# One program of 256-token halves, with layer 1's modulation and context scan issued between layer 0's expert slots

**Trace summary.** One profiled execution on the slowest core, in us unless ns is written; L12 is line 12 of the kernel. 1 busy time (PEld: TensorE's weight loads), 2 busy tenths in 40 slices (PEclk: granted clock), 3 DMA queues, 4 the chain that ended last, 5 costly groups with the idle time before them and its releaser, 6 DMA issues. The chain is left out here.

```text
span 4072.0 us, 31924 instructions
## 1 busy us (share of the span) xinstructions
PE 2920.3 (72%) x8852; PEld 1434.6 (35%) x8852; DVE 1815.4 (45%) x4318; ACT 695.0 (17%) x1532; POOL 1886.4 (46%) x1695
## 2 busy tenths in 40 slices
PE   8896979791666666766666677886969616666767
PEld 1446934341222222222222223254966502222223
DVE  1334420206756656566555541135241185566541
ACT  0224420101111111111111111023510101111111
POOL 0002300003777777777777774000500067777774
PEclk9897989895889989999998999997989859899899
DMA  7200031115999999999999997620031379999997
GB/s 274 94 30 1 1 127 52 72 42 182 327 336 341 352 341 349 357 343 353 347 351 338 356 366 272 242 98 9 1 127 64 112 273 339 349 361 356 352 366 260
DMA packets 287011, 948.09 MB, mean 233 GB/s; under 512 B 30097, under 2 KB 31121, under 8 KB 286361
## 3 DMA queue, kind: packets, MB, share of 16 engines
q0 software_dynamic: 221184, 805.40, 53.9%
q1 hardware_dynamic: 65696, 141.22, 9.6%
HBM read 945.40 MB, written 1.11 MB: 232 GB/s over the span
## 5 line engine op out<-in xcount | busy, mean ns | idle before, releaser
L1312 PE MATMUL bank<-exp_V,exp_dg 128*128 128x512 f32 x3072 | 1543.9, 641 | 879.4 <-DMA exp_V<-in_peer_v,exp_idv 352.0
L1312 PEld LDWEIGHTS bank<-exp_V,exp_dg 128*128 128x128 f32 x3072 | 577.4, 202 | 1844.6 <-issue 1666.7
L1246 DVE CUSTOM_DVE_ANT_0 exp_U<-exp_U,exp_hc 128x1024 f32<-128x1024 f32 x768 | 920.5, 1225 | 624.1 <-DMA exp_U<-in_peer_u,exp_idu 497.9
L1143 POOL DMA_INDIRECT exp_V<-in_peer_v,exp_idv x768 | 879.9, 1146 | 325.5 <-issue 185.0
L1135 POOL DMA_INDIRECT exp_U<-in_peer_u,exp_idu x768 | 857.6, 1117 | 271.3 <-issue 213.2
L1289 ACT ACTIVATE exp_dg<-cst,exp_wt 128x128 f32<-128x128 f32 x768 | 276.4, 395 | 1037.4 <-PE bank L1312 657.8
L397 PE MATMUL bank<-hT,inp_w 128*128 128x512 f32 (+1 forms) x640 | 238.4, 536 | 15.0 <-ACT hT L290 15.0
L992 POOL MEMSET qry_eps<- 128x1 f32 x2 | 0.2, 99 | 506.8 <-POOLq L132 506.8
L469 POOL TENSOR_TENSOR dn_ml<-dn_MT,dn_lvl 128x512 f32<-128x512 f32 x96 | 122.2, 1274 | 241.8 <-DVE dn_R L594 158.0
L219 PE MATMUL bank<-mod_w,mod_sT 128*2 128x512 f32 x384 | 168.6, 602 | 29.5 <-DMA mod_w<-in_w_mod 29.5
L1037 PE MATMUL bank<-qry_h2T,qry_wq 128*128 128x512 f32 (+1 forms) x512 | 170.9, 498 | 6.5 <-ACT qry_h2T L1004 6.5
(11 more groups left out here) (204 smaller groups left out, 2646.4 us busy)
## 6 DMA issues: line engine op xcount, KB each, us to landing
mod_w<-in_w_mod SPq DMA_DIRECT2D x24, 2048.0 KB
...
exp_U<-in_peer_u,exp_idu POOLq DMA_INDIRECT x768
exp_V<-in_peer_v,exp_idv POOLq DMA_INDIRECT x768
...
```

What stands on the lines that cost most here:

```text
L1143: pool.indirect_dma_start(out=V[:, k % VR, :], out_offset=None, in_=v_tab, in_offset=bass.IndirectOffsetOnAxis(ap=idv[:, 1 - par, k:k + 1] ...
L1246: dve.tensor_tensor_reduce(U[:, k % UR, :], U[:, k % UR, :], hc[:], 1.0, 0.0, ALU.mult, ALU.add, a[:, k:k + 1]).then_inc(u_used, 1)
L1312: mm = pe.matmul(acc[half][:], dg[:, k % DR, :], V[:, k % VR, half * BANK:(half + 1) * BANK], start=(k == 0), stop=(k == PAIR - 1))
```

**Timings so far.**

| | us |
|---|---|
| median of 3 runs | 3956.53 (3954.08 to 3957.29) |
| span of the profiled execution | 4072.0 |
| PE busy | 2920.3 (72%) |
| POOL busy | 1886.4 (46%) |
| DVE busy | 1815.4 (45%) |
| ACT busy | 695.0 (17%) |
| DMA engines, mean share that q0 (gathers) took | 53.9% |

**Reference program.**

```python
def hybrid_layer(x, xc, mod, modc, w_in, ..., update_ctx):
    sh1, sc1, gt1, sh2, sc2, gt2 = jnp.split(mod, 6, axis=-1)
    qkv, z, pin, b_raw, a_raw, gd, gp = split_columns(modulate(rmsnorm(x, norm_mix), sh1, sc1) @ w_in)
    qkv_c, z_c, ... = split_columns(modulate(rmsnorm(xc, norm_mix), csh1, csc1) @ w_in)
    o_lat, o_ctx = bidirectional_delta(dn_inputs(qkv, ...), dn_inputs(qkv_c, ...))   # context state seeds the latent scan
    y_dn, y_pool = dn_output(o_lat, z, dn_out_norm), multiscale_pool(pin, pool_w, pool_scale, rows)
    x = x + gt1 * (sigmoid(gd) * (y_dn @ w_up_dn) + sigmoid(gp) * (y_pool @ w_up_pool)) @ w_out
    x = x + gt2 * peer_ffn(modulate(rmsnorm(x, norm_ffn), sh2, sc2), peer_wq, peer_keys, peer_u, peer_v)
    if update_ctx:                                   # layer 0 only
        xc = xc + ...                                # the same two steps for the context tokens
```

```python
a = einsum('nhkd,nd->nhk', u_tab[e], h)              # one row of 1024 of u per token and expert
y = einsum('nhk,nhkd->nd', softmax(top_s) * gelu(a), v_tab[e])   # and one row of v
```

**Modification.** The program becomes one block. Each phase becomes a class whose methods (one per engine) are generators that stop at every `yield`; a list of stage names, `order`, says which stage each engine advances next, and all five engines walk the same list. A stage waits for the stage ahead in its lane on every engine (`enter`, `leave`); there are two lanes, S and F. Semaphores are never cleared, and all loops are unrolled.

A half is 256 tokens: h = 0 context (`c`), h = 1 latent (`l`). Every phase now runs per half, over 256 columns, and so with half the groups: `in`, `gt` (the branch gates, now a stage of their own), `dn` (4 groups, 24 steps), `mg`, `qy`. The new order is: modulation chunks 0 to 7 of layer 0 and `in0c`; `dn0c` with the gates `gt0c` and modulation chunks 8 to 19 between its steps; `mg0c`, `qy0c`; then chunks 20 to 23, `in0l`, `dn0l`, `gt0l`, `mg0l`, `qy0l`; then the 512 slots of layer 0 (`ex0`). Between slots 222 and 293 all 24 modulation chunks of layer 1 are issued (`mod1`), between slots 293 and 512 the k and v part of layer 1's context half (`in1c`: 4 of the 10 weight chunks) and its scan (`dn1c`). After the slots come `in1l`, `dn1l` with `gt1l` between, `mg1l`, `qy1l`, the 256 slots of `ex1`, and the final norm per tile.

All weights pass through one ring of three buffers of 1 MB (256 columns each), loaded by SP in the order of use; the host hands them over in that layout, so that each partition's 8 KB are contiguous. The expert stage has 8 u buffers, 6 v buffers and 6 diagonals. It keeps a v slot 35 slots behind its u slot on ScalarE and TensorE and 32 behind at the issue, sums a whole tile (128 slots) in PSUM before it takes the banks out, reads token rows and ids in place (no copies), and has the top-16 work in 14 pieces, one group ahead.

The core of the diff (the mixer stages are the old phases for one half; they are left out but for the names):

```diff
-        LEAD = 2
-        U = ph.sb("U", [P, UR, D])
-        V = ph.sb("V", [P, VR, D])
...
-                    for k in range(PAIR):
-                        if u:
-                            if k == 0:
-                                pool.wait_ge(idu_ready, g + 1)
-                                pool.sem_inc(pace, 1)
-                            pool.wait_ge(u_used, PAIR * g + k + 1)
-                            pool.sem_inc(pace, 1)
-                            pool.indirect_dma_start(out=U[:, k % UR, :], out_offset=None, in_=u_tab,
-                                                    in_offset=bass.IndirectOffsetOnAxis(ap=idu[:, par, k:k + 1], axis=0)).then_inc(u_in[k % UR], 16)
-                        if v:
...
-                            pool.wait_ge(v_used, PAIR * (g - 1) + k + 1)
-                            pool.sem_inc(pace, 1)
-                            pool.indirect_dma_start(out=V[:, k % VR, :], out_offset=None, in_=v_tab,
-                                                    in_offset=bass.IndirectOffsetOnAxis(ap=idv[:, 1 - par, k:k + 1], axis=0)).then_inc(v_in[k % VR], 16)
-                body(0, 0, True, False)
-                body(1, 1, True, True)
-                with pool.Fori(2, G - 1, 2) as g:
-                    body(g, 0, True, True)
-                    body(g + 1, 1, True, True)
-                body(G, 0, False, True)
...
-                    for half in range(2):
-                        own(dve.tensor_tensor(yt[:, half * BANK:(half + 1) * BANK], acc[half][:],
-                                              gt2[:, bass.ds((tile // 2) * D + half * BANK, BANK)], ALU.mult))
...
-        for layer in range(DEPTH):
-            mod_phase(nc, K, W, layer)
...
-                with ExitStack() as q:
-                    K.qkv = q.enter_context(nc.sbuf_tensor(f"qkv{layer}", [P, 12, TOK], F32))
-                    inproj_phase(nc, K, W, layer)
-                    delta_phase(nc, K, W, layer)
-                merge_phase(nc, K, W, layer)
-            with ExitStack() as mid:
-                K.h2 = mid.enter_context(nc.sbuf_tensor(f"h2_{layer}", [P, TILES, D], F32))
-                K.h2f = K.h2[:].rearrange("p t d -> p (t d)")
-                K.sc = mid.enter_context(nc.sbuf_tensor(f"sc{layer}", [P, TILES * 2048], F32))
-                query_phase(nc, K, W, layer)
-                expert_phase(nc, K, W, layer)
-        final_phase(nc, K, W, out)
...
+NR = 3
+UR, VR, DR = 8, 6, 6
+LAG = PAIR + 3
...
+    def take(self, C, source):
+        n = len(self.chunks)
+        self.chunks.append(source)
+        self.at.append(C.now)
+        return n, self.tile[:, n % NR, :].rearrange("p (k n) -> p k n", n=256)
+    def wait(self, pe, n):
+        pe.wait_ge(self.landed[n % NR], 16 * (n // NR + 1))
+    def load(self, sp, n):
+        if n >= NR:
+            sp.wait_ge(self.used, n - NR + 1)
+        sp.dma_start(self.tile[:, n % NR, :], self.chunks[n]).then_inc(self.landed[n % NR], 16)
...
+    def enter(self, eng):
+        if self.enters:
+            eng.wait_ge(self.lane.sem, self.enters)
+    def leave(self, eng):
+        eng.drain().then_inc(self.lane.sem, 1)
...
+        for s in range(self.NS + PAIR):
+            if s < self.NS:
+                g, k = s // PAIR, s % PAIR
+                if k == 0:
+                    pool.wait_ge(*self.ids_ready(g + 1))
+                if s >= UR:
+                    pool.wait_ge(*self.u_used(s - UR + 1))
+                pool.indirect_dma_start(out=self.U[:, s % UR, :], out_offset=None, in_=u_tab,
+                                        in_offset=bass.IndirectOffsetOnAxis(ap=self.ids[:, g % 4, k:k + 1], axis=0)).then_inc(self.u_in[s % UR].sem, 16)
+            v = s - PAIR
+            if v >= 0:
+                g, k = v // PAIR, v % PAIR
+                if v >= VR:
+                    pool.wait_ge(*self.v_used(v - VR + 1))
+                pool.indirect_dma_start(out=self.V[:, v % VR, :], out_offset=None, in_=v_tab,
+                                        in_offset=bass.IndirectOffsetOnAxis(ap=self.ids[:, g % 4, k:k + 1], axis=0)).then_inc(self.v_in[v % VR].sem, 16)
+            yield
...
+        for _ in range(self.PIECES + LAG):
+            yield
+        for wait in self.acc_waits:
+            pe.wait_ge(*wait)
+        for v in range(self.NS):
+            if v and v % P == 0:
+                pe.wait_ge(*self.acc_free(v // P))
+            pe.wait_ge(*self.dg_ready(v + 1))
+            pe.wait_ge(*self.v_in[v % VR](16 * (v // VR + 1)))
+            for n in range(2):
+                mm = pe.matmul(C.bank[n][:], self.dg[:, v % DR, :], self.V[:, v % VR, n * BANK:(n + 1) * BANK],
+                               start=(v % P == 0), stop=(v % P == P - 1))
+            mm.then_inc(self.v_used.sem, 1)
...
+        for s in range(self.NS + LAG):
+            g, k = s // PAIR, s % PAIR
+            if k == 0 and 0 < s <= self.NS:
+                act.wait_ge(*self.u_used(s))
+                if g >= 3:
+                    act.wait_ge(*self.wt_ready(g - 2))
+                act.activation(self.ga[:, (g - 1) % 2], self.a[:, (g - 1) % 2], ACT.Gelu).then_inc(self.gelu_ready.sem, 1)
+            v = s - LAG
+            if v >= 0:
+                if v % PAIR == 0:
+                    act.wait_ge(*self.wt_ready(v // PAIR + 1))
+                if v >= DR:
+                    act.wait_ge(*self.v_used(v - DR + 1))
+                act.activation(self.dg[:, v % DR, :], C.cst[:, C_ID:C_ID + P], ACT.Copy,
+                               scale=self.wt[:, (v // PAIR) % 2, v % PAIR:v % PAIR + 1]).then_inc(self.dg_ready.sem, 1)
+            yield
...
+        for s in range(self.NS + LAG + 1):
+            g, k = s // PAIR, s % PAIR
+            if s < self.NS:
+                tile = s // P
+                if k == 0 and g >= 2:
+                    dve.wait_ge(*self.gelu_ready(g - 1))
+                dve.wait_ge(*self.u_in[s % UR](16 * (s // UR + 1)))
+                dve.tensor_tensor_reduce(self.U[:, s % UR, :], self.U[:, s % UR, :], self.queries[tile // 2].h2[:, tile % 2, :], 1.0, 0.0,
+                                         ALU.mult, ALU.add, self.a[:, g % 2, k:k + 1]).then_inc(self.u_used.sem, 1)
+            if g + 1 < self.G and k in self.POS:
+                next(pick)
+            if s > LAG and (s - LAG) % P == 0:
+                tile = (s - LAG) // P - 1
+                dve.wait_ge(*self.v_used(P * (tile + 1)))
+                dve.wait_ge(*self.gt2_in(16 * (tile + 1)))
+                for n in range(2):
+                    own(dve.tensor_tensor(self.gt2[:, n * BANK:(n + 1) * BANK], C.bank[n][:], self.gt2[:, n * BANK:(n + 1) * BANK], ALU.mult))
+                own.wait()
+                dve.sem_inc(self.acc_free.sem, 1)
+                x = C.x[:, 2 * self.half(tile) + tile % 2, :]
+                dve.tensor_tensor(x, x, self.gt2[:], ALU.add).then_inc(self.collected.sem, 1)
...
+    st["in0l"] = InStage(C, S, 0, 1, full, [C.x_in[t](16) for t in (2, 3)], Room(nc, (re_end + 28800, end)), keep)
...
+    st["ex0"] = ExpertStage(C, 0, [st["qy0c"], st["qy0l"]], [(S.sem, early_end)], [(F.sem, after_mod0b)], Room(nc, RE))
+    st["mod1"] = ModStage(C, S, 1, 0, 24, (2, 3), Room(nc, RSL))
...
+    st["in1c"] = InStage(C, S, 1, 0, kv, [st["ex0"].collected(2)], Room(nc, RSL), keep)
+    st["dn1c"] = DeltaStage(C, S, 1, 0, st["in1c"], False, Room(nc, RSL, (ring_end, ring_end + 8192), (ring_end + 16512, rc_end)), keep)
...
+    st["in1l"] = InStage(C, S, 1, 1, full, [st["ex0"].collected(4)], Room(nc, RE), keep, [st["ex0"].collected(4)])
...
+    fill0 = t("gt0c", 16) + t("mod0b", 14)
+    order = ["start", "in0c"] + ["mod0a"] * 4 + ["in0c"] + ["mod0a"] * 6 + ["in0c"] * 12
+    f = iter(names(fill0))
+    for n in range(40):
+        order.append("dn0c")
+        for _ in range(1 if n < 8 else 2 if n >= 32 else n % 4 == 0):
+            order += [x for x in [next(f, None)] if x]
+    order += list(f) + ["mg0c"] * 10 + ["qy0c"] * 4
+    E = ExpertStage.PIECES
+    for n in range(7):
+        order += ["qy0c", "ex0", "ex0"]
+    side = (t("mod0g", 6, 3) + t("in0l", 3, 3) + t("in0l", 11, 7) + t("dn0l", 40, 3) + t("gt0l", 16, 4) + t("mg0l", 10, 7) + t("qy0l", 11, 8))
+    order += names(side) + ["ex0"] * 222
+    order += spread("ex0", t("mod1", 26), 222, 2 * P + LAG + 2)
+    side = t("in1c", 4, 3) + t("in1c", 4, 7) + t("dn1c", 40, 3)
+    order += spread("ex0", side, 2 * P + LAG + 2, 4 * P)
+    order += ["ex0"] * (st["ex0"].ticks - E - 4 * P)
+    order += ["in1l"] * 14
+    f = iter(["gt1l"] * 16)
+    for n in range(40):
+        order.append("dn1l")
+        for _ in range(1 if n < 8 or n >= 32 else 0):
+            order += [x for x in [next(f, None)] if x]
+    order += list(f) + ["mg1l"] * 10 + ["qy1l"] * 4
+    for n in range(7):
+        order += ["qy1l", "ex1", "ex1"]
+    order += ["fin"] + ["ex1"] * (P + LAG + 2) + ["fin"] + ["ex1"] * (st["ex1"].ticks - E - P - LAG - 2) + ["fin"]
+    hold = {("gt0l", 0): (S.sem, dn0l_end)}
```

(8 more changed lines are left out.)

2660 lines of the change are left out of this document (1517 added, 1143 removed).

**Forecast.** The prediction took gather transfers to bound the expert slots, with no engine full. From 4072, terms +3, +61, -318, -20 and -4 gave 3794 us, times 0.9716 is 3686 us; range 3600 to 3830.

**After the run.** Run time went down by 7.2%.

| | before | after |
|---|---|---|
| median, us | 3956.91 (3954.08 to 3982.44, 4 runs) | 3674.18 (3669.76 to 3676.36, 4 runs) |
| ratio of the times, 95% interval | | 0.9277 (0.9249 to 0.9305) |
| span of the profiled execution | 4072.0 | 3674.6 |

The forecast was 3686 in 3600 to 3830. That the total came within 12 us is luck in these two.

The account below looks back on a forecast made before the run.

Parts of the forecast that it names:

- Between the layers: Last slot of layer 0 to first of layer 1: only the latent half remains, 728 to 410 us, -318 us.
- The front: Layer 0 ahead of its slots: all stages by halves, first slot at 960 us against 957.1, +3 us.
- I cost these at nothing; their cover is the gathers' time: Layer 0's slots: extra VectorE work (80 us) and GpSimd mask products (31 us) add nothing; if cover fails for VectorE, +80.
- R1: Rival, chance 0.17: context chain in layer 0's slots is not hidden and stops gathers, adding 164 us; 3846 us.
- second term: Layer 0's slots: 60 first group, 1402 slots, 84 loads, 30 stops, 63 end; 1639 against 1578, +61 us.
- queue's 2.86 us: Gather queue's own time per expert slot, 53.9% of 4072.0 us over 768 slots; slots were put at 2.92.
- R2: Rival, chance 0.13: expert slots pass at the queue's own 2.86 us with no stops; 3616 us.
- modulation's bytes: Layer 1's modulation loaded during layer 0's slots: 25.2 MB at 366 GB/s, costing 69 us there.
- scale: Whole-kernel sum multiplied by 0.9716, the median 3956.53 over the profiled span 4072.0 us: 3794 becomes 3686.
- R3: Rival, chance 0.07: expert rings of 8 u and 6 v buffers are too short for VectorE's pauses, +361 us; 4037 us.
- port: Slots: VectorE and GpSimd share an exclusive SBUF port, so guest VectorE work would wait beside gathers; no size given.
- signs named: Layer 0's slots: pitch 2.86 to 2.98 us before slot 222; DMA share over 0.9 from slot 293 to 512.

Follow-up runs that it names:

- second recording: The kernel before, unchanged, recorded once more: span 3961.1 us beside a time of 3963.0 us.
- experiment 4: Changed kernel with mod1, in1c and dn1c all issued behind layer 0's last slot instead of between slots: 3773.1 us.
- experiment 3: Changed kernel with in1c and dn1c issued behind layer 0's last slot instead of between slots: 3727.8 us.
- Experiment 2: Changed kernel with VectorE waiting for the last scores of layer 0's latent query before its first u slot: 3725.95 us.
- experiment 6: Changed kernel with each gathered row 512 elements instead of 1024, VectorE and TensorE work the same: 3733.9 us.
- experiment 9: Changed kernel with VectorE reading the token's row from PSUM in layer 1's slots 32 to 255: 3638.5 us.
- experiment 10: Changed kernel with dn1c's mask products on VectorE and token rows in PSUM in both layers' slots 32 to 255: 3566.7 us.
- experiment 11: Changed kernel with gathered rows of 512 elements and VectorE's multiply over 256 of 1024 columns: 3444.3 us.

**Why the prediction was right, and which of its steps failed.**

It was right in its largest term. The first two were far off, and their errors cancelled by luck. The five terms of the sum against what they measured, before (second recording) to changed:

| term | forecast | measured |
|---|---|---|
| to the first u slot | +3 | 957.9 to 877.5: -80 |
| to the last v slot of layer 0 | +61 | 1485 to 1641: +156 |
| to the first slot of layer 1 | -318 | 734 to 406: -328 |
| to its last v slot | -20 | 768 to 737: -31 |
| the rest | -4 | 16.1 to 12.1: -4 |
| sum | -278 | -287 |

- **Between the layers**, the term that makes the gain, was right by its parts: the modulation and a context half left this stretch, the latent half stayed. Experiments 4 and 3 price them at 92 and 150 us alone. But 85 us of the 328 come without the guests leaving, more than the parts of the forecast allow for (728 - 103 - 164 - 410 = 51).
- **The front failed.** "Latent half: ... 69, 84: to 960" set the query stage and then the u-only group one after the other. Experiment 2 showed them side by side (52 us). In that place the group takes 81 us instead of 60, so at the first v slot 61 of the 83 us are left (958.9 against 1020). The halves as such went as worked out: the gates of `dn0c` first at 142.5 where 136 was the start of the scan, `mg0c` at 344.6 against 343.
- **"I cost these at nothing; their cover is the gathers' time" failed.** It was said of VectorE's 80 us and GpSimd's 31 us of guest work, with 30 us for stops beside it. The context half costs 107 us in the slots, not 45 (30 for stops and 15 for its bytes). The true place is between the forecast and R1, which gave all 164 us. The cover did not exist, because GpSimd's queue, which issues the gathers, was full: mask products, longer gathers and waits for v buffers are 32, 35 and 38 us (experiment 4).
- **The rest of the second term's 95 us.** The u-only group was to be 21 us shorter than before and is 7 longer (28). The slots were to win 29 us by the lower pitch and won 6 (experiment 4). The guests cost 155 us where 114 were forecast (41).
- **The bound was named wrongly.** "No engine is full, the transfers nearly are" came from busy shares. POOL's 1071.7 us with 955 instructions and 0.30 us of issue ahead of each are, by this estimate, 1358 of 1397 us. With half the bytes the pitch did not fall (experiment 6); without the second SBUF input it did (experiment 9).
- **The queue's 2.86 us was no floor.** R2 rested on it. Gathers passed at 2.78 in the changed kernel and at 2.60 in experiment 10, where the DMA share reads 1.02. The packets' time of a slot is no constant, so a share near 1 did not mark a limit. Even at 2.60 the transfers are not shown to be the bound, since experiment 11 has that pitch at a share of 0.73.
- **The modulation's bytes** were taken at 69 us and cost 48. That stretch ran at 404 GB/s, above the best slice of the earlier trace rows (366) and above the 373 of slots alone, so part of the bytes found room that the slots had left.
- **The scale failed.** 0.9716 was a property of one recording. It turned the sum's -278 into a forecast of -270; measured are -287 in the recordings and -283 in the medians.
- **R3** did not come true at 8 and 6 buffers, but 5 and 4 lose 280 us and 7 and 7 gain 35, so the edge of the rings was nearer than 0.07 suggested. It was the v ring's, behind TensorE, and R3's evidence, VectorE's idle of the earlier trace rows, was the disturbance.
- **The port**: the forecast set the Trainium skill's rule beside the earlier trace rows, whose idle the second recording does not have, and left the sum alone. In the undisturbed rows what the rule describes takes the two gathers of a slot from 1.88 us to 2.17.
- **The signs named** told little. The pitch before slot 222 is 2.81, below the 2.86 to 2.98 named, and the share from slot 293 on stayed over 0.9 (0.91) as it should, while the slots there took 107 us more.
